# Context rows' residual, norm and router moved from the convolution stage into the routing stage

**Profiler page.** The page is one execution under the profiler, slowest core; times in us unless marked ns, Lnnn a source line. Parts: engine busy times, 40 slices in busy tenths (PEclk is TensorE's granted clock), DMA queues, the critical chain, the costliest instruction groups (busy, mean ns, idle before and its releaser), DMA issues. The chain is left out here.

```text
span 4116.0 us, 55500 instructions
## 1 busy us (share of the span) xinstructions
PE 3789.2 (92%) x23454; PEld 3037.8 (74%) x23454; DVE 1613.1 (39%) x2864; ACT 1146.8 (28%) x2920; POOL 178.1 (4%) x110
## 2 busy tenths in 40 slices
PE   8899998997959999999889999989889599999996
PEld 3466875666429999999735778656664399999995
DVE  4238723878351111111152487248783511111112
ACT  3452212874111111111144322138721111111112
POOL 0000001000000000000000000110000000000000
PEclk9899999998979999999999999999999699999998
DMA  7411021003346787777482110210122477877774
GB/s 276 150 48 50 30 81 71 1 1 115 111 168 230 280 279 272 267 271 271 174 300 95 49 43 30 88 61 1 53 81 104 159 266 275 280 280 270 274 280 173
DMA packets 319422, 648.97 MB, mean 158 GB/s; under 512 B 19838, under 2 KB 57342, under 8 KB 318408
## 3 DMA queue, kind: packets, MB, share of 16 engines
q1 hardware_dynamic: 305640, 596.14, 40.0%
q0 software_dynamic: 9216, 33.56, 3.5%
q10 hardware_dynamic: 4320, 15.73, 1.0%
HBM read 581.41 MB, written 63.98 MB: 157 GB/s over the span
## 5 line engine op out<-in xcount | busy, mean ns | idle before, releaser
L2156 PE MATMUL ps<-arena 128*128 128x144 f32 x8192 | 1016.3, 287 | 6.7 <-DVE arena L2333 6.7
L2156 PEld LDWEIGHTS ps<-arena 128*128 128x128 f32 x8192 | 1009.4, 191 | 14.6 <-DVE arena L2333 14.6
L291 PE MATMUL ps<-arena 128*128 128x384 f32 x1920 | 628.6, 488 | 2.5 <-PEq L89 2.5
L291 PEld LDWEIGHTS ps<-arena 128*128 128x128 f32 x1920 | 364.0, 191 | 250.5 <-issue 6.4
L2180 PE MATMUL ps<-arena 128*128 128x144 f32 x4096 | 507.1, 286 | 0.0
L2180 PEld LDWEIGHTS ps<-arena 128*128 128x128 f32 x4096 | 503.6, 190 | 0.0
L2344 DVE TENSOR_TENSOR arena<-arena,ps 128x144 f32<-128x144 f32 x256 | 77.9, 304 | 921.5 <-ACT arena L2247 921.5
L2247 ACT ACTIVATE arena<-ps 128x144 f32<-128x144 f32 x256 | 74.3, 290 | 987.9 <-PE ps L2156 987.9
L433 ACT ACTIVATE arena<-ps 128x384 f32<-128x384 f32 (+1 forms) x192 | 86.1, 448 | 692.5 <-PE ps L291 461.5
L2333 DVE TENSOR_SCALAR arena<-ps,mod 128x128 f32<-128x128 f32 x248 | 84.6, 403 | 448.6 <-PE ps L2134 448.6
L288 PE MATMUL ps<-arena 128*128 128x256 f32 x1152 | 257.3, 381 | 0.0
(11 more groups left out here) (327 smaller groups left out, 3509.9 us busy)
## 6 DMA issues: line engine op xcount, KB each, us to landing
arena<-in_w_gate SPq DMA_DIRECT2D x64, 2048.0 KB, 8.0
arena<-in_w_up SPq DMA_DIRECT2D x64, 2048.0 KB, 14.1
arena<-in_w_down SPq DMA_DIRECT2D x64, 2048.0 KB, 12.4
arena<-in_w_mod SPq DMA_DIRECT2D x24, 2048.0 KB, 15.2
arena<-in_w_in SPq DMA_DIRECT2D x28, 1024.0 KB, 5.2
arena<-in_dft_units SPq DMA_DIRECT2D x26, 512.0 KB, 10.2
arena<-x_rows SPq DMA_DIRECT2D x23, 512.0 KB, 6.1
x_rows<-arena ACTq DMA_DIRECT2D x18, 512.0 KB, 2.6
```

Of the source, the lines that this page charges most:

```text
L291: last = nc.tensor.matmul(m.ps[:, at:at + TC], m.Wr[:, slot % 2, k, jj * P:(jj + 1) * P], m.hT[:, k, q * TC:(q + 1) * TC], start=(k == 0), ...
L2156: last = nc.tensor.matmul(m.ps[:, at:at + CAP], m.wbuf[:, 2 * h + which, k, q * P:(q + 1) * P], m.xe[:, e % 2, k, :], start=(k == 0), stop ...
```

**Starting point.**

| what | value |
|---|---|
| time, median of 3 | 4112.74 us (4112.61 to 4116.45) |
| the profiled execution's own time, and its span | 4117.9 us, 4116.0 us |
| mean granted clock of TensorE over the span | 0.956 |
| busy over the span | TensorE 92%, VectorE 39%, ScalarE 28%, GpSimd 4% |
| routing stage of the two layers: first instruction of VectorE | 1182.2 us, 3222.2 us |
| routing stage of the two layers: last instruction of the choice (L2320) | 1228.4 us, 3268.4 us |
| TensorE busy and granted clock, 3073 to 3222 us (projection) | 140.89 of 149 us, 0.97 |
| TensorE busy and granted clock, 3222 to 3277 us (routing) | 13.89 of 55 us, 0.53 |
| TensorE busy and granted clock, 3277 to 3325 us (first experts) | 48.00 of 48 us, 0.97 |

**Task.**

```python
mix = jnp.concatenate([o_hg, o_da, o_hy], axis=-1) @ p['w_out'].astype(F32)
x = x + g1 * mix
h2 = _rmsnorm(x, p['norm_g'][1]) * (1.0 + sc2) + sh2
x = x + g2 * _ec_ffn(h2, p['w_router'], p['w_gate'], p['w_up'], p['w_down'])

def _ec_ffn(h, w_router, w_gate, w_up, w_down):
    cap = EC_CAPACITY_FACTOR * T // N_EXPERTS          # 128 of 1,024 latent tokens, 16 of 128 context tokens
    aff = jax.nn.softmax(jnp.einsum('btd,de->bte', h, w_router.astype(F32)), axis=-1)
    gate, idx = lax.top_k(jnp.swapaxes(aff, 1, 2), cap)
    xs = jax.vmap(lambda hb, ib: hb[ib])(h, idx)
    hid = silu(xs @ w_gate) * (xs @ w_up)              # for each of the 16 experts
    out = (hid @ w_down) * gate[..., None]             # added back to the chosen tokens' rows
```

**Change tried.** The convolution stage now does residual, norm, transposes and router for the eight latent tiles alone. The context tile is still projected there, in three pieces with the latent tiles' remaining small matmuls between them, and its projection stays in PSUM. The routing stage scales it, adds the residual on GpSimd, and runs square, root, norm, transposes, shaping, router and softmax of the context as steps between the rounds of the latent search, which now comes first; the two rounds of the context's search follow the latent search's ninth round, and its one-hot matrix the eleventh. The context's rows are read from the layer's input and no longer stored in between. The last of the first expert's six weight loads waits for the scaling, as its buffer overlays the gate's.

```diff
-            for t in range(NT):
...
+            for t in range(LT):
...
-                if t == LT:
-                    pe.wait_ge(s["ctx_result"], 8)
                 for h in range(2):
                     last = project(t, h, range(KD) if t else range(KD - 1, KD))
                 last.then_inc(s["projected"], 1)
                 if t:
                     turn_x(t - 1)
-                if t in (5, 8):
-                    turn_logits(t // 3 - 1)
+                if t == 5:
+                    turn_logits(0)
                 if t in (4, 7):
                     router(t // 3 - 1)
-            turn_x(NT - 1)
+            pe.wait_ge(s["scaled"], LT - 1)
+            pe.wait_ge(s["ctx_result"], 8)
+            project(LT, 0, range(KD))
+            turn_logits(1)
+            turn_x(LT - 1)
+            project(LT, 1, range(KD // 2))
             router(2)
+            project(LT, 1, range(KD // 2, KD))
             turn_logits(2)
...
-            for t in range(NT):
+            for t in range(LT):
...
-            shape_h(NT - 1)
+            shape_h(LT - 1)
...
-            nc.scalar.activation(m.aff.rearrange("p t e -> p (t e)"), m.ps[:, 3584:3584 + NT * E], ACT.Copy)
+            nc.scalar.activation(m.aff[:, 0:LT, :].rearrange("p t e -> p (t e)"), m.ps[:, 3584:3584 + LT * E], ACT.Copy)
...
-            for t in range(NT):
-                g = 0 if t < LT else 1
+            for t in range(LT):
...
-            shape_h(NT - 1)
+            shape_h(LT - 1)
...
-            sp.dma_start(m.x_p[:, :], m.x_dram[LAT:TOK, :]).then_inc(s["x_ctx_loaded"], 16)
+            sp.dma_start(m.x_p[:, :], m.x_in(l)[LAT:TOK, :]).then_inc(s["x_ctx_loaded"], 16)
...
+                    elif c == len(CH) - 1:
+                        sp.wait_ge(s["ctx_scaled"], 1)
                     sp.dma_start(m.wbuf[:, c], m.d[name][l, e].rearrange("(k p) (h n) -> h p k n", p=P, n=512)[h])\
...
+            pool.wait_ge(s["x_ctx_loaded"], 16)
+            pool.wait_ge(s["ctx_scaled"], 1)
+            nc.gpsimd.tensor_tensor(m.x_p, m.x_p, m.dx_ctx, ALU.add).then_inc(s["ctx_updated"], 1)
             pool.wait_ge(s["chosen"], 1)
...
-            pe.wait_ge(s["aff"], 1)
-            nc.tensor.transpose(m.ps[0:E, 1024:1024 + P], m.affp[:, LT // 2, 0:E], m.ident[:, :]).then_inc(s["turned"], 1)
+            pe.wait_ge(s["aff"], 2)
+            for t in range(LT // 2):
+                last = nc.tensor.transpose(m.ps[0:E2, 1024 + t * P:1024 + (t + 1) * P], m.affp[:, t, :], m.ident[:, :])
+            last.then_inc(s["turned"], 1)
+
+            pe.wait_ge(s["ctx_normed"], 1)
+            for k in range(KD):
+                last = nc.tensor.transpose(m.ps[:, 2048 + k * P:2048 + (k + 1) * P], m.xbuf[:, LT, k * P:(k + 1) * P],
+                                           m.ident[:, :])
+            last.then_inc(s["ctx_turned"], 1)
+            pe.wait_ge(s["ctx_shaped"], 1)
+            for k in range(KD // 4):
+                for j in range(4):
+                    last = nc.tensor.matmul(m.ps[32 * j:32 * (j + 1), 3072:3072 + P], m.wr[:, j * 2 + k, :],
+                                            m.hT[:, j * 2 + k, LAT:TOK], start=(k == 0), stop=(k == KD // 4 - 1))
+            last.then_inc(s["ctx_routed"], 1)
+            pe.wait_ge(s["ctx_kept"], 1)
+            nc.tensor.matmul(m.ps[:, 3584:3584 + E], m.by_expert[:, LAT:TOK], m.select_e[:, :], start=True, stop=True)\
+                .then_inc(s["ctx_logits"], 1)
             pe.wait_ge(s["aff"], 3)
-            for t in range(LT // 2):
-                last = nc.tensor.transpose(m.ps[0:E2, 512 + t * P:512 + (t + 1) * P], m.affp[:, t, :], m.ident[:, :])
-            last.then_inc(s["turned"], 1)
+            nc.tensor.transpose(m.ps[0:E, 1536:1536 + P], m.affp[:, LT // 2, 0:E], m.ident[:, :]).then_inc(s["turned"], 1)
...
             act.wait_ge(s["centred"], 1)
-            nc.scalar.activation(m.aff[:, :, :], m.aff[:, :, :], ACT.Exp).then_inc(s["exps"], 1)
+            nc.scalar.activation(m.aff[:, 0:LT, :], m.aff[:, 0:LT, :], ACT.Exp).then_inc(s["exps"], 1)
             act.wait_ge(s["turned"], 1)
-            nc.scalar.activation(m.aff_t[0:E, LAT // 2:LAT // 2 + P], m.ps[0:E, 1024:1024 + P], ACT.Copy)\
+            nc.scalar.activation(m.aff_t[0:E2, 0:LAT // 2], m.ps[0:E2, 1024:1536], ACT.Copy).then_inc(s["aff_t"], 1)
+            act.wait_ge(s["ctx_updated"], 1)
+            nc.scalar.activation(m.sq_ctx, m.x_p, ACT.Square, accum_out=m.ss[:, LT:NT]).then_inc(s["ctx_squared"], 1)
+            act.wait_ge(s["ctx_mean"], 1)
+            nc.scalar.activation(m.rt[:, LT:NT], m.ms[:, LT:NT], ACT.Sqrt).then_inc(s["ctx_root"], 1)
+            act.wait_ge(s["ctx_inverse"], 1)
+            nc.scalar.activation(m.xbuf[:, LT, :], m.x_p, ACT.Copy, scale=m.rs[:, LT:NT]).then_inc(s["ctx_normed"], 1)
+            act.wait_ge(s["ctx_turned"], 1)
+            for k in range(KD):
+                last = nc.scalar.activation(m.hT[:, k, LAT:TOK], m.ps[:, 2048 + k * P:2048 + (k + 1) * P], ACT.Identity,
+                                            bias=m.mod[:, 3 * KD + k, 1:2], scale=m.mod[:, 4 * KD + k, 1:2])
+            last.then_inc(s["ctx_shaped"], 1)
+            act.wait_ge(s["ctx_routed"], 1)
+            nc.scalar.activation(m.by_expert[:, LAT:TOK], m.ps[:, 3072:3072 + P], ACT.Copy).then_inc(s["ctx_kept"], 1)
+            act.wait_ge(s["ctx_centred"], 1)
+            nc.scalar.activation(m.aff[:, LT, :], m.aff[:, LT, :], ACT.Exp).then_inc(s["ctx_exps"], 1)
+            act.wait_ge(s["turned"], 2)
+            nc.scalar.activation(m.aff_t[0:E, LAT // 2:LAT // 2 + P], m.ps[0:E, 1536:1536 + P], ACT.Copy)\
                 .then_inc(s["aff_t"], 1)
-            act.wait_ge(s["turned"], 2)
-            nc.scalar.activation(m.aff_t[0:E2, 0:LAT // 2], m.ps[0:E2, 512:1024], ACT.Copy).then_inc(s["aff_t"], 1)
             for k in range(KD):
                 act.wait_ge(s["hot_turned"], k + 1)
...
         def _(dve):
             c = Count(s["found"])
-            sm = m.small[:, 0:NT]
-            lg = m.aff[:, :, :]
+            half = LT // 2
+            sm, lg = m.small[:, 0:LT], m.aff[:, 0:LT, :]
             nc.vector.memset(m.affp[:, :, E:32], 0.0)
             c.then_wait(dve, nc.vector.tensor_reduce(sm, lg, AX.X, ALU.max))
-            nc.vector.tensor_tensor(m.aff[:, :, :], lg, sm.unsqueeze(2).to_broadcast([P, NT, E]), ALU.subtract)\
+            nc.vector.tensor_tensor(lg, lg, sm.unsqueeze(2).to_broadcast([P, LT, E]), ALU.subtract)\
                 .then_inc(s["centred"], 1)
+            nc.vector.tensor_tensor(m.dx_ctx, m.ps[:, 0:D], m.gbo[:, 1, :], ALU.mult).then_inc(s["ctx_scaled"], 1)
             dve.wait_ge(s["exps"], 1)
-            c.then_wait(dve, nc.vector.tensor_reduce(sm, m.aff[:, :, :], AX.X, ALU.add))
+            c.then_wait(dve, nc.vector.tensor_reduce(sm, lg, AX.X, ALU.add))
             c.then_wait(dve, nc.vector.reciprocal(sm, sm))
-
-            half = LT // 2
-            for cols, out in ((slice(LT, NT), m.affp[:, half:half + 1, 0:E]), (slice(0, half), m.affp[:, 0:half, 0:E]),
-                              (slice(half, LT), m.affp[:, 0:half, 32:E2])):
-                n = cols.stop - cols.start
-                nc.vector.tensor_tensor(out, m.aff[:, cols, :], sm[:, cols].unsqueeze(2).to_broadcast([P, n, E]),
+            for cols, out in ((slice(0, half), m.affp[:, 0:half, 0:E]), (slice(half, LT), m.affp[:, 0:half, 32:E2])):
+                nc.vector.tensor_tensor(out, m.aff[:, cols, :], sm[:, cols].unsqueeze(2).to_broadcast([P, half, E]),
                                         ALU.mult).then_inc(s["aff"], 1)
...
+            def ctx_mean():
+                dve.wait_ge(s["ctx_squared"], 1)
+                nc.vector.tensor_scalar(m.ms[:, LT:NT], m.ss[:, LT:NT], 1.0 / D, EPS, ALU.mult, ALU.add)\
+                    .then_inc(s["ctx_mean"], 1)
+
+            def ctx_inverse():
+                dve.wait_ge(s["ctx_root"], 1)
+                nc.vector.reciprocal(m.rs[:, LT:NT], m.rt[:, LT:NT]).then_inc(s["ctx_inverse"], 1)
+
+            sc = m.small[:, LT:NT]
+
+            def ctx_centre():
+                dve.wait_ge(s["ctx_logits"], 1)
+                logits = m.ps[:, 3584:3584 + E]
+                c.then_wait(dve, nc.vector.tensor_reduce(sc, logits, AX.X, ALU.max))
+                nc.vector.tensor_scalar(m.aff[:, LT, :], logits, sc, None, ALU.subtract).then_inc(s["ctx_centred"], 1)
+
+            def ctx_affinities():
+                dve.wait_ge(s["ctx_exps"], 1)
+                c.then_wait(dve, nc.vector.tensor_reduce(sc, m.aff[:, LT, :], AX.X, ALU.add))
+                c.then_wait(dve, nc.vector.reciprocal(sc, sc))
+                nc.vector.tensor_scalar(m.affp[:, half, 0:E], m.aff[:, LT, :], sc, None, ALU.mult).then_inc(s["aff"], 1)
+
+            def ctx_choice():
+                dve.wait_ge(s["aff_t"], 2)
+                for n in range(RP):
+                    best_of(E, LAT // 2, LAT // 2 + P, CAP_L + 8 * n)
```

(77 more changed lines are left out.)

**Effect.** The edit hardly moved the run time (-0.49%).

| | before | after |
|---|---|---|
| time, median | 4112.74 us (5 runs, 4112.15 to 4116.45) | 4092.48 us (5 runs, 4091.49 to 4096.71) |
| ratio, 95% interval | | 0.9951 [0.994, 0.9961] |
| the profiled execution's own time, its span | 4117.9 us, 4116.0 us | 4091.86 us, 4090.1 us |
| mean granted clock of TensorE | 0.956 | 0.960 |

The kernel is 20.3 us faster, 3.7 us more than the 16.6 forecast, and inside the range of 4090 to 4103.

The account below looks back on a forecast made before the run. No large engine full at the convolution stage's end, VectorE the chain in routing: 12.0 us removed, less 3.0 given back (-1.5 + 3.0 + 1.5) and 0.7 stalls, is 8.3 per layer, 16.6 in two; 4096 us, range 4090 to 4103.

Parts of the forecast that it names:

- 12.0 us a layer off the end of the stage: Convolution stage's end: last latent tile's small matmuls spread through the context's 14.0 us projection, tail hidden, 12.0 us removed per layer.
- A latent search that starts 1.5 us earlier relative to the logits' copy: Routing stage, VectorE: latent search starts about 5.0 us after the copy instead of 6.5, scaling mostly hidden behind the exponential.
- 3.0 us for the context's search inside the rounds: Routing stage, VectorE: the latent rounds then also carry the context's search, adding 3.0 us per layer.
- 1.5 us of new small operations: Routing stage, VectorE: new small operations among the latent rounds add some 1.5 us per layer.
- 0.7 us of stalls: Routing stage: allowance per layer for waits on the context's steps, with GpSimd's residual add priced at 3.4 us.
- The strongest way to slower: Routing stage: GpSimd and context chain late enough to hold every inserted step, some 9 us per layer, 4121; slower 0.02.
- Nothing downstream takes the gain back: After routing: expert matmuls keep their order and their weights arrive in time, so the 8.3 us per layer stays.

**Why the prediction was right, and where its terms missed.**

**The main cause.** The time fell by 20.3 us because the context tile's tail (scaling, residual, square, norm, transposes, shaping, router, logits) no longer stands alone at the end of the convolution stage. It now runs in the routing stage behind VectorE's latent search, where TensorE, ScalarE and GpSimd had little to do. The stage ends 11.6 us earlier in the first layer and 12.2 in the second, and the routing stage gives back 1.8 us in each. Two runs carry this. With the same work but the context's chain put ahead of the search rounds, the kernel took 4123.82 us, 31.3 more than the changed one and above the 4113.19 before: the chain is long, and only the rounds' cover makes the move pay. With the context's tail moved but its projection left in one piece, 10.67 of the second layer's 12.2 us remained.

**12.0 us a layer off the end of the stage.** Right in size: 11.62 and 12.18. The two instants it was taken from were right too: the end of the projection was put at 3209.3 us and that of the logits' copy at 3209.8, and measured from tile 7's scaling and laid on the time of the kernel before they came at 3208.96 and 3209.63. Wrong in what it was put down to. The prediction named the threading of the last latent tile's transposes, router and logits through the projection. With these put back behind the projection the stage ended only 1.5 us later and the kernel took 4095.53 us. The larger part comes from the context's own work leaving. In the kernel before there were 6.9 us between the end of the projection (3206.26 us) and the context's transposes (3213.19 us), of which TensorE was busy for 1.45, and then the context's transposes, router and logits with waits between them:

```profile
3213.19 1.94 PE L1670 MATMUL ps<-ident,arena 128*128 128x128 f32 x8 [5.48 <-DVE arena L1998]
...
3216.63 2.79 PE L1684 MATMUL ps<-arena 128*32 128x384 f32 x16 [1.51 <-DVE arena L1998]
...
3220.02 1.46 PE L1692 MATMUL ps<-select_e_sb,arena 128*128 128x16 f32 x6 [0.60 <-ACT arena L1813]
...
3224.85 1.05 PE L2092 MATMUL ps<-ident,arena 128*48 128x128 f32 x4
```

The first three of these rows ran at a granted clock of 0.50 (3213.19 to 3221.81 us), the lower of TensorE's two levels; the last are the transposes of the latent affinities in the routing stage. The same three groups for the tiles before, with TensorE full ahead of them, took 1.04, 1.50 and 0.74 us. So some 2.9 of the 12.2 us, by estimate from these rows, are matmuls at the lower clock that no longer stand on the path. It is also why the first layer gained less: there the six matmuls of the logits took 0.89 us and not 1.46.

**A latent search that starts 1.5 us earlier relative to the logits' copy.** It was 2.22 us in the second layer (6.51 before, 4.29 after). The scaling of the context, 1.22 us on VectorE, hid behind ScalarE's table load and exponential as forecast. Of the 0.72 us more than forecast, 0.43 are TensorE's clock: the four transposes of the affinities took 0.62 us against 1.05 before (granted clock 0.93 from 3192.4 to 3196.7 us, against 0.50 from 3222.2 to 3228.3 us before). That part was luck: the prediction has no term for it, and with the context's chain put ahead of the rounds the same transposes, behind the same stage, took 1.05 us in one layer and 0.62 in the other. The remaining 0.3 us is the forecast's own start, put at 5.0 us behind the copy; with the transposes at 1.05 us and the projection in one piece the search began 4.72 us behind it.

**3.0 us for the context's search inside the rounds.** Right: 3.04 us, from 3218.34 to 3221.38.

**1.5 us of new small operations.** Over-sized: they lengthened the gaps between rounds by 0.07, 0.07, 0.36 and 0.53 us, 1.03 in all. The prediction gave no parts for its 1.5; the durations of the seven operations add up to 1.28 us. The mean and the reciprocal have durations of 0.15 and 0.17 us and cost 0.07 each, and each overlaps the next round's first instruction. So an independent small operation in an already busy queue cost half its duration.

**0.7 us of stalls.** None occurred. GpSimd's add took 2.34 us, not the 3.4 that were taken from a GpSimd multiplication of the same shape elsewhere in the kernel, and every inserted step found its input ready. The tightest is the mean, whose sum of squares was there 0.46 us ahead of its slot in the second layer and only 0.10 us in the first. With an add of 3.4 us it would have come some 0.6 and 0.9 us late, by estimate, so the term hung on that one price. What held the add was not the scaling, which ended at 3194.57 us, but the load of the context's rows: the add began at 3197.33 us, released by that DMA.

**The strongest way to slower.** The prediction had the chain hold every inserted step, at some 9 us a layer, and gave 4121 us for it. That did not come about. Its arithmetic does not hold either: 12.0 less 3.0 less 9 is nothing, which gives the 4112.7 us of the kernel before, and no term is named for the other 8 us. With the chain uncovered the loss was 15.7 and 15.4 us a layer and the kernel took 4123.82 us, so the danger was real and larger than the 9 us.

**Nothing downstream takes the gain back.** Nearly so: the cast that closes the search came 9.82 and 10.39 us earlier, the first expert's first activation 10.02 and 9.51 us. The second layer lost 0.9 us there and the first gained 0.2; the stretch between the two differed by 1.1 us between the layers of the kernel before too.

The sum closes. The forecast gave back 3.7 us a layer; less 0.7 for the earlier start, 0.5 for the small operations and 0.7 for the stalls, that is 1.8, and the trace of the second layer has 1.79. To the cast the change brings 9.82 and 10.39 us, 10.1 a layer, where 8.3 was forecast; 0.7, 0.5 and 0.7 more make 10.2. So the forecast time came from three terms that were all too pessimistic, with the large one right.

The prediction's two terms for the new order of the searches, a start 1.5 us earlier and 3.0 us of context search inside the rounds, make a cost of 1.5 us a layer. The kernel before with only that order changed bears this out: its trace shows the routing stage 1.2 us longer in each layer, and it took 4118.15 against 4113.19 us. The context's search had been filling the wait for the latent affinities, from 3.5 to 4.7 us behind the copy. The new order is needed because the context is not ready earlier, and it is part of the price. The 1.79 us that the routing stage grew by come out of this as well: 1.2 for the order and 1.0 for the small operations, less 0.4 for the quicker transposes.

On GpSimd beside VectorE: the first latent round took 2.29 us from start to start with GpSimd's add running through most of it, the same 2.29 as without it, and the add took 2.34 us there as well as beside an idle VectorE, when the chain stood ahead of the rounds. In the Trainium skill, SBUF — State Buffer, section "Who interferes with whom", a VectorE instruction with at most one SBUF input and outside its two-port modes doesn't contend with GpSimd. By that rule, the trace agrees: MAX8, FIND_INDEX8 and MATCH_REPLACE8 read one tensor each. The Trainium skill, GPSIMD Engine Reference, section 3.1, has a float32 add of 2,048 columns at 1.96 times VectorE's time. At the 1,024 columns here it is 2.34 us against 1.23 for VectorE's add of the same size, 1.9 times.

What stays open: of the 20.3 us between the medians, 19.5 are located in the two traces, and the difference is less than either kernel's spread. For the kernel with only the search order changed, the trace accounts for 2.4 of 5.0 us; the interval of 0.4 to 8.2 us allows it, and nothing further was tried. Why the transposes of the affinities were quick in some layers and slow in others is open too.

**What to carry to other kernels.**

A serial tail at a stage's end is worth moving when the next stage is held by one engine and leaves the others idle: its latency then hides behind that engine's queue, and only the steps that the busy engine itself executes are paid, here 1.8 us for 12 gained. Place each step at the first slot where its input is surely there, as the same chain uncovered cost over 15 us a layer. Price an operation from rows in which its neighbours are like those that it will have: the add's price was taken from rows with VectorE at work beside them, and was 1 us too high. Before crediting a reordering, look at what the old order was filling: the search put second had been covering a wait of the one now put first.

**What the runs showed of the hardware that was not expected.**

- The four float32 transposes of the latent affinities took either 0.62 or 1.05 us behind 3.3 us of idle time on TensorE. They took 0.62 us in both layers of the changed kernel and 1.05 us in both with the context's projection in one piece, where gaps of 0.93 and 0.49 us had come before. But with the context's chain ahead of the rounds, they took 1.05 us in the first layer and 0.62 in the second, behind the same 19.55 us without a gap. The gaps therefore don't decide it. The granted clock in those stretches, 0.72 and 0.74 against 0.93 to 1.00, lies between the two levels of 1.2 and 2.4 GHz or at the higher one; what moved it from one to the other is not shown.
- ScalarE's switch from squares to the square root cost 1.28 us of table load and no more: the square's last part ended at 3200.85 us, the load began at 3200.87 and the root at 3202.16. The Trainium skill, ScalarE: Activation LUTs, section "What ACT_TABLE_LOAD costs", puts a switch at about 1283 ns of load and 1380 ns of drain. The load agrees; where page and trace differ, on the drain, the trace decides for this place: the root began 1.31 us behind the square.
- GpSimd's operations of one shape are not of one duration: in the changed kernel the add of 128x1024 float32 took 2.34 us, and a multiplication of that shape on another line 3.39 us (median). The multiplication had a 1.23 us operation of VectorE beside it, which reads and writes the same 128x1024. Where they overlapped for 1.11 us the multiplication took 3.31 us, and where they overlapped for 1.19 us it took 3.39: without the overlap 2.20 us remain in both. The extra time thus fits the neighbour and not the multiplication, but no run has the multiplication alone, so that is not shown.
